# Forward v copies held on chip, a second state buffer in the x tiles, and gate rows spread by DMA

### What does this kernel compute?

```python
sh1, sc1, g1, sh2, sc2, g2 = jnp.split(silu(c) @ w_ada + b_ada, 6, axis=-1)
px = (x * (1 + sc1) + sh1) @ w_in
ya = gmlp_mix(u, v, ...)                       # gelu, head norm, 128x128 mixing
hb = mlstm_chunkwise(q, k, v, ...)             # forward and backward, chunks of 128
#   per chunk:  C = w_old * C + k^T (w_k * v)      (the state scan)
#               h = (q k^T * w) v + q C, divided by max(|den|, .)
y = head_norm(concat(ya, hb)); y[mLSTM half] *= sigmoid(o)
x = layer_norm(ALPHA * x + g1 * (y @ w_out))
f = (silu(gate) * val) @ w_down                # gate, val: conv of x' @ w_up
x = layer_norm(ALPHA * x + g2 * f)
```

### Which lines change?

- Forward v: the staging tile, the store to DRAM and the reload are gone. ScalarE writes each of the 16 weighted copies to a place of its own (`vfw`): behind the state buffers, in the two accumulators of the modulation, and in rows of the modulated x whose tokens are done. The 129th column, the weight itself, is written once for all tiles as `GWb`, and products that took 129 columns take 128 and 1.
- State buffers: the second one lies in the x tiles, so x is loaded after the scan.
- Gate rows: each is stored from its column layout to DRAM (8 values in each of 128 partitions), and read back by a transfer that repeats the row in every partition. The diagonals, the matmuls and their evictions are gone.
- Waits: the first products of the scan no longer wait for the last gMLP tile, and VectorE no longer waits for GpSimd's last normalisation before the scan.

```diff
--- before.py
+++ after.py
@@ -110,7 +110,7 @@
     x1s_d = nc.dram_tensor("x1s", [TOK, D], F32).ap()
     ya_d = nc.dram_tensor("ya_s", [NT, 128, 512], BF16).ap()
     og_d = nc.dram_tensor("og_s", [NT, 128, 512], F32).ap()
-    vws_d = nc.dram_tensor("vw_s", [NT, 128, 516], BF16).ap()
+    g_d = [nc.dram_tensor("g%d_s" % (i + 1), [D], F32).ap() for i in range(2)]
 
     def sb(name, shape, dt=F32):
         return nc.alloc_sbuf_tensor("s_" + name, list(shape), dt)
@@ -160,6 +160,7 @@
     xt = [sb("xt%d" % i, [128, D]) for i in range(2)]
     ktok = ARENA[:, A_KTOK + 16384:A_KTOK + 24576].rearrange("p (a b) -> p a b", a=NT)
     vbw = ARENA[:, A_KTOK + 24576:A_KTOK + 24576 + NT * 516].rearrange("p (a b c) -> p a b c", a=NT, b=4)
+    GWb = sb("gwb", [128, NT, 4], BF16)
     PA = ARENA32[:, A_PA // 2:A_PA // 2 + 5136]
     gsm = sb("gsm", [128, 544])
     mhalf = gsm[:, 400:408]
@@ -223,16 +224,17 @@
     mngT = sb("mngT", [128, 8])
     ln1c = sb("ln1c", [128, 2, 8])
     h2c = sb("h2c", [128, 2, 8])
-    SS = [PA[:, i * 1032:(i + 1) * 1032].rearrange("p (a b) -> p a b", a=8) for i in range(2)]
+    SS = [[PA[:, i * 129:i * 129 + 129] for i in range(8)], [xt[i // 4][:, i % 4 * 129:i % 4 * 129 + 129] for i in range(8)]]
     SB = ARENA[:, 0:NT * 1032].rearrange("p (c a b) -> p c a b", c=NT, a=8)
-    vw = [ARENA[:, A_KTOK:A_KTOK + NT * 516].rearrange("p (a b c) -> p a b c", a=NT, b=4), vbw]
-    vst = [ARENA[:, A_PA + 8224 + i * 516:A_PA + 8740 + i * 516].rearrange("p (a b) -> p a b", a=4) for i in range(3)]
+    vfw = ([ARENA[:, A_PA + 8224 + i * 512:A_PA + 8736 + i * 512] for i in range(4)]
+           + [m.bitcast(BF16)[:, i * 512:(i + 1) * 512] for m in (acc0, m3b) for i in range(2)]
+           + [ARENA[:, A_KTOK + i // 2 * 2048 + i % 2 * 512:A_KTOK + i // 2 * 2048 + i % 2 * 512 + 512] for i in range(8)])
+    vfw = [v.rearrange("p (a b) -> p a b", a=4) for v in vfw]
     w_out = ARENA[:, 16512:24704].rearrange("p (k n) -> p k n", k=8)
     Z0 = (A_KTOK + NT * 516) // 2
     zb = [ARENA32[:, Z0 + i * 1024:Z0 + (i + 1) * 1024] for i in range(3)]
     wst = zb[0:2]
     g1bc = zb[2]
-    diag1 = ARENA32[:, A_TMP // 2:A_TMP // 2 + 1024]
 
     Z2 = A_KTOK // 2 + 8192
     x1a = [ARENA32[:, o:o + 1024] for o in (33896, 34920, 35944, 42600)]
@@ -336,17 +338,14 @@
     s_m3 = sem("mod3_written")
     s_oin = sem("own_edge_and_gate_matmuls")
 
-    s_vwst = [sem("v_forward_%d_stored" % i) for i in range(3)]
-    s_vwl = [sem("v_forward_%d_landed" % i) for i in range(4)]
     s_vwr = sem("v_weighted_backward")
     s_kv = sem("kv_matmuls")
     s_su = sem("state_updated")
     s_Sb = sem("state_cast")
     s_wst = [sem("w_out_rows0_landed"), sem("w_out_rows1_landed")]
     s_wsc = sem("w_out_scaled")
-    s_diag = sem("diag_written")
-    s_bc = sem("row_broadcast_matmuls")
-    s_bce = sem("row_broadcast_written")
+    s_gst = [sem("gate_row%d_stored" % (i + 1)) for i in range(2)]
+    s_gbc = [sem("gate_row%d_spread" % (i + 1)) for i in range(2)]
     s_cols = sem("h2_columns")
 
     s_wdn = sem("w_dn_landed")
@@ -443,14 +442,17 @@
             sp.wait_ge(s_og1, i + 1)
             sp.dma_start(out=og_d[i], in_=og_t[i % 2]).then_inc(s_ogst[i % 2], 16)
 
-        def store_vw(i):
-            sp.wait_ge(s_vev, NSLT + 8 * (i // 2) + 5 + 2 * (i % 2))
-            sp.dma_start(out=vws_d[i], in_=vst[i % 3].rearrange("p a b -> p (a b)")).then_inc(s_vwst[i % 3], 16)
-
+        def store_gate(n, base, done):
+            sp.wait_ge(s_m3, done)
+            sp.dma_start(out=g_d[n].rearrange("(k p) -> p k", p=128), in_=mod[:, base:base + 8, 0], allow_slow_non_contiguous=True).then_inc(s_gst[n], 16)
+
+        def spread_gate(n, dst):
+            sp.wait_ge(s_gst[n], 16)
+            sp.dma_start(out=dst, in_=g_d[n].partition_broadcast(128)).then_inc(s_gbc[n], 16)
+
+        store_gate(0, 16, NM3 // 8)
         for pr in range(NT // 2):
-            store_vw(2 * pr)
             store_og(2 * pr)
-            store_vw(2 * pr + 1)
             store_ya(2 * pr)
             store_og(2 * pr + 1)
             store_ya(2 * pr + 1)
@@ -473,11 +475,7 @@
 
         sp.wait_ge(s_vps, NSLT + 64)
         sp.wait_ge(s_kps, NK0 + 32)
-        for b in range(3):
-            sp.wait_ge(s_vwst[b], 16 * len(range(b, NT, 3)))
-        for j in range(4):
-            sp.dma_start(out=ARENA[:, A_KTOK + 2064 * j:A_KTOK + 2064 * (j + 1)].rearrange("p (a n) -> p a n", a=4),
-                         in_=vws_d[4 * j:4 * j + 4].rearrange("a p n -> p a n")).then_inc(s_vwl[j], 16)
+        spread_gate(0, g1bc)
 
         def load_w_out(k):
             if k >= 2:
@@ -491,7 +489,6 @@
             sp.wait_ge(s_ogst[b], 16 * (NT // 2))
         sp.wait_ge(s_ya, NT)
         for i in range(2):
-            load_x(i)
             load_og(i)
         for k in range(2, 8):
             load_w_out(k)
@@ -499,6 +496,9 @@
         sp.wait_ge(s_kv, 2 * (NT - 1))
         load_y(0)
         load_y(1)
+        sp.wait_ge(s_Sb, NT)
+        load_x(0)
+        load_x(1)
 
         def store_zn(i):
             sp.wait_ge(s_zn, i + 1)
@@ -553,6 +553,8 @@
 
         ffn_load(0)
         ffn_load(1)
+        store_gate(1, 40, 8)
+        spread_gate(1, g2bc)
         for i in range(NT):
             if i + 2 < NT:
                 ffn_load(i + 2)
@@ -878,33 +880,25 @@
             uvo_mm(i1, q0 + 6, VCOL)
             uvo_mm(i1, q0 + 7, 2560)
 
-        def bcast_row(n, dg, bank):
-            pe.wait_ge(s_diag, n + 1)
-            for hlf in range(2):
-                for k4 in range(4):
-                    k = hlf * 4 + k4
-                    mm = pe.matmul(PB[bank + hlf][:, k4 * 128:(k4 + 1) * 128], lhsT=ones, rhs=dg[:, k * 128:(k + 1) * 128], start=True, stop=True)
-            mm.then_inc(s_bc, 1)
-
-
         def kv_mm(j):
             if j >= 2:
                 pe.wait_ge(s_su, 2 * (j - 1))
             for d, c in enumerate((j, NT - 1 - j)):
-                if d == 0:
-                    pe.wait_ge(s_vwl[j // 4], 16)
                 for h in range(4):
-                    mm = pe.matmul(PB[4 * (j % 2) + 2 * d + h // 2][:, (h % 2) * 256:(h % 2) * 256 + 129], lhsT=ktok[:, c, h * 128:(h + 1) * 128], rhs=vw[d][:, c, h, :], start=True, stop=True)
+                    at = PB[4 * (j % 2) + 2 * d + h // 2][:, (h % 2) * 256:(h % 2) * 256 + 129]
+                    if d:
+                        mm = pe.matmul(at, lhsT=ktok[:, c, h * 128:(h + 1) * 128], rhs=vbw[:, c, h, :], start=True, stop=True)
+                    else:
+                        pe.matmul(at[:, 0:128], lhsT=ktok[:, c, h * 128:(h + 1) * 128], rhs=vfw[c][:, h, :], start=True, stop=True)
+                        mm = pe.matmul(at[:, 128:129], lhsT=ktok[:, c, h * 128:(h + 1) * 128], rhs=GWb[:, c, h:h + 1], start=True, stop=True)
                 mm.then_inc(s_kv, 1)
 
-        pe.wait_ge(s_ya, NT)
         pe.wait_ge(s_kto, NT)
         pe.wait_ge(s_vev, NSLT + 64)
+        pe.wait_ge(s_kta, NK0 + 32)
         pe.wait_ge(s_vwr, NT)
-        pe.wait_ge(s_kta, NK0 + 32)
         kv_mm(0)
-        bcast_row(0, diag1, 6)
-        pe.wait_ge(s_bce, 1)
+        pe.wait_ge(s_ya, NT)
         for j in range(1, NT - 1):
             kv_mm(j)
 
@@ -929,9 +923,9 @@
             for d in range(2):
                 for h in range(4):
                     n = d * 4 + h
-                    pe.matmul(PB[5 + d][:, h * 128:(h + 1) * 128], lhsT=Pm[c % 2][d][:, h, :], rhs=vw[d][:, c, h, 0:128], start=True, stop=False)
+                    pe.matmul(PB[5 + d][:, h * 128:(h + 1) * 128], lhsT=Pm[c % 2][d][:, h, :], rhs=vbw[:, c, h, 0:128] if d else vfw[c][:, h, :], start=True, stop=False)
                     pe.matmul(PB[5 + d][:, h * 128:(h + 1) * 128], lhsT=qkT[:, h, cs], rhs=SB[:, c, n, 0:128], start=False, stop=True)
-                    pe.matmul(PB[7][:, n:n + 1], lhsT=Pm[c % 2][d][:, h, :], rhs=vw[d][:, c, h, 128:129], start=True, stop=False)
+                    pe.matmul(PB[7][:, n:n + 1], lhsT=Pm[c % 2][d][:, h, :], rhs=vbw[:, c, h, 128:129] if d else GWb[:, c, h:h + 1], start=True, stop=False)
                     mm = pe.matmul(PB[7][:, n:n + 1], lhsT=qkT[:, h, cs], rhs=SB[:, c, n, 128:129], start=False, stop=True)
             mm.then_inc(s_num, 1)
 
@@ -1023,7 +1017,7 @@
             if q < 4:
                 pe.wait_ge(s_ta, 2 * (NUNIT - 4 + q) + 2)
             elif q == 5:
-                pe.wait_ge(s_bce, 2)
+                pe.wait_ge(s_m3, 8)
             else:
                 pe.wait_ge(s_z2, 1 if q == 4 else q - 4)
             if i == 0:
@@ -1039,8 +1033,6 @@
             for j in range(4):
                 mod3_part(b, PB[0][:, 4 * (b - 6):4 * (b - 6) + 4], j)
         down(0)
-        pe.wait_ge(s_m3, 8)
-        bcast_row(1, zq[2], 0)
         for i in range(1, NT):
             down(i)
 
@@ -1075,6 +1067,7 @@
 
             act.wait_ge(s_gm[3], 1)
             act.activation(out=GW[:, 2, :, :], in_=li, func=AF.Exp)
+            act.activation(out=GWb[:], in_=li[:, :, 0:4], func=AF.Exp)
```

(37 more changed lines are left out.)

### What does the profiler show before the change?

One profiled execution on the slowest core, in us unless ns is written; L12 is line 12 of the kernel. 1 busy time (PEld: TensorE's weight loads), 2 busy tenths in 40 slices (PEclk: granted clock), 3 DMA queues, 4 the chain that ended last, 5 costly groups with the idle time before them and its releaser, 6 DMA issues.

```text
span 1199.3 us, 21217 instructions; the slowest of 8 cores (1187.4 to 1199.3 us)
## 1 busy us (share of the span) xinstructions
PE 1039.3 (87%) x6402; PEld 534.9 (45%) x6402; DVE 838.5 (70%) x1953; ACT 602.0 (50%) x1171; POOL 656.3 (55%) x645
## 2 busy tenths in 40 slices
PE   4787988898889999983368878899999999999995
PEld 0243556455454444443245554344444444444442
DVE  0147666777758787775768884789888887756757
ACT  0054445435445676674838887666566565410000
POOL 1457247008004878775544531688998885345454
PEclk9888798899999999995569999999999999999998
DMA  8989976625100111116215964777788764323332
GB/s 224 225 240 238 227 252 188 211 79 186 45 1 32 41 54 49 46 54 207 79 54 163 231 193 130 191 142 141 137 156 159 147 98 53 88 88 106 128 119 88
DMA packets 114544, 158.59 MB, mean 132 GB/s; under 512 B 51072, under 2 KB 63744, under 8 KB 114432
## 3 DMA queue, kind: packets, MB, share of 16 engines
q1 hardware_dynamic: 60816, 133.51, 35.3%
q0 software_dynamic: 51600, 23.06, 16.1%
q10 hardware_dynamic: 2016, 0.67, 0.3%
HBM read 146.70 MB, written 33.57 MB: 150 GB/s over the span
## 4 chain that ended last, share of the span: by engine, by line
PE 62%; DVE 13%; ACT 7%; issue 6%; DMA 6%; POOL 3%; SPq 2%; DVEq 0%; ACTq 0%; POOLq 0%
PE pball L991 24%; PE pball L1033 11%; PE pball L818 7%; PE pball L730 4%; PE pball L825 3%; DMA s_arena<-ctxfT 3%; PE pball L716 3%; ACT s_arena L1243 2%; SPq L410 1%; PE pball L958 1%; DMA s_arena<-w_ada 1%; DVE s_arena L1500 1%; ACT s_arena L1285 1%; DVE s_arena L1498 1%; DVE s_arena L1710 1%
## 5 line engine op out<-in xcount | busy, mean ns | idle before, releaser
L991 PE MATMUL pball<-s_arena 128*128 128x512 bf16 x1344 | 292.3, 381 | 1.8 <-ACT s_arena L1285 1.8
L991 PEld LDWEIGHTS pball<-s_arena 128*128 128x128 bf16 x1344 | 131.9, 98 | 161.3 <-issue 4.2
L1907 POOL TENSOR_SCALAR s_arena<-s_arena,s_mod 128x512 bf16<-128x512 f32 (+1 forms) x136 | 107.0, 806 | 138.3 <-PE pball L730 68.4
L1033 PE MATMUL pball<-s_arena 128*128 128x512 bf16 x672 | 145.4, 379 | 0.0
L1321 ACT ACTIVATE s_xt<-pball,s_fcb,s_fcw 128x512 f32<-128x512 f32 x112 | 87.1, 782 | 72.7 <-PE pball L991 72.6
L818 PE MATMUL pball<-s_arena 128*128 128x512 bf16 x512 | 117.6, 382 | 2.0 <-DVE s_arena L1650 2.0
L730 PE MATMUL pball<-s_arena 128*128 128x512 bf16 x400 | 116.3, 404 | 0.0
L716 PE MATMUL pball<-s_arena 128*128 128x512 bf16 (+1 forms) x416 | 109.9, 393 | 0.9 <-DVE s_mod L1560 0.9
L2029 POOL TENSOR_TENSOR s_arena<-s_xt 128x512 bf16<-128x512 f32 x56 | 71.6, 1279 | 67.3 <-ACT s_xt L1312 66.9
L1818 DVE SCALAR_TENSOR_TENSOR s_xt<-pball,s_fcw,s_xt 128x504 f32<-128x504 f32 x112 | 81.1, 735 | 36.2 <-ACT s_xt L1321 35.7
L1033 PEld LDWEIGHTS pball<-s_arena 128*128 128x128 bf16 x672 | 65.8, 98 | 78.8
(11 more groups left out here) (278 smaller groups left out, 2128.1 us busy)
## 6 DMA issues: line engine op xcount, KB each, us to landing
s_arena<-xoT SPq DMA_DIRECT2D x12, 2048.0 KB, 13.2
x1s<-s_arena SPq DMA_DIRECT2D x32, 512.0 KB, 4.6
s_arena<-x1s SPq DMA_DIRECT2D x32, 512.0 KB, 6.0
s_arena<-w_up POOLq DMA_DIRECT2D x42, 256.0 KB, 5.0
s_arena<-w_ada SPq DMA_DIRECT2D x4, 2048.0 KB, 26.1
s_arena<-w_ada SPq DMA_DIRECT2D x32, 256.0 KB, 6.9
s_arena<-xT SPq DMA_DIRECT2D x4, 2048.0 KB, 11.7
s_xt<-x SPq DMA_DIRECT2D x16, 512.0 KB, 5.8
```

What stands on the lines that cost most here:

```text
L991: mm = pe.matmul(PB[2 * ((u + 3) % 4) + w], lhsT=w_up[fc % NWU][:, w, k, :], rhs=h2T[:, k, g * 512:(g + 1) * 512], start=(k == 0), stop=(k ...
L1033: mm = pe.matmul(PB[b + hlf], lhsT=gT[fc][:, i * 128:(i + 1) * 128], rhs=w_dn[fc][:, hlf * 512:(hlf + 1) * 512], start=(fc == 0), stop=(fc ...
L1907: ins = pool.tensor_scalar(out=hTs[HB[sl]][:, k, g * W:(g + 1) * W], in0=xin[:, k, :], scalar1=mod[:, 8 + k, vec:vec + 1], scalar2=mod[:, ...
```

### How long did it take before?

| | us |
|---|---|
| median of 3 executions | 1206.11 |
| lowest, highest | 1201.81, 1324.55 |
| profiled execution: its own time | 1200.86 |
| profiled execution: span of the slowest core | 1199.3 |
| spans of the 8 cores | 1187.4 to 1199.3 |

### What happened to the run time?

About level: a run takes 0.49% less time than it did.

| | before | changed |
|---|---|---|
| median of 20 executions, us | 1202.56 | 1198.14 |
| ratio of the times | | 0.9951, 95% interval 0.9936 to 0.9967 |
| profiled execution, its own time, us | 1200.86 | 1192.55 |
| profiled execution, spans of the 8 cores, us | 1187.4 to 1199.3 | 1182.9 to 1191.0 |

The kernel became 0.5% faster, about 6 us, where 18 us were forecast. The medians include disturbed executions, which the ratio leaves out.

A forecast was written before the change was run, and what follows sets the result against it. The prediction took a queue of waits between projection and state scan, not any engine's throughput, as the bound; 16 us there plus 1.8 us of broadcast, about 18 us, gave 1206 to 1188 us, range 1180 to 1200.

The forecast's parts named there:

- the 1.8 us of broadcast: Down projection: TensorE no longer broadcasts the second gate row between the first two tiles, a forecast gain of 1.8 us.
- the scan starts earlier: Between projection and state scan: without reload and broadcast, the scan's second step starts near 541 us, not 557.1; 16 us gained.
- The scan kept its pace: State scan: ScalarE's casts set its pace in both versions, so it does not change; four extra one-column products fit idle TensorE time.
- The scaling of w_out: Before the output matmuls: the first spread row lands near 550 us, scaling ends near 581, before its use at 598; hidden.
- the price of the second row: Down projection: second gate row is back and spread 12 us after 1042; first tile finishes 2 us later, at no cost.
- the strongest way to a slower kernel: Down projection: second row's store takes over 30 us, banks run full, time 1232 us; slower by over 2% given 0.03.
- the fifth: Down projection: the tile at which TensorE first waits for the first tile, 18 us on, so its delay costs nothing.
- The first row's store: Start of the own projection: considered only for w_out's scaling, which waits for the spread row; no loss forecast.

### Why was the prediction wrong, and what was right in it?

**Main cause.** The kernel became 0.5% faster, 6 us, and not 18, because the two gate rows were stored to DRAM in 1,024 pieces of 4 bytes each. The rest of the change gained some 17 us; the first store gave back 4.0 us and the second 7.7 us, which already counts the 1.8 us of broadcast that it saved (means over the 8 cores). The first held up TensorE's work behind it, although nobody waits for that store; the second made the row late, so that TensorE's banks ran full. With the rows stored in 128 pieces of 32 bytes, which puts their values in another order and so gives wrong gates for the same work, the kernel took 0.9857 of the time before, 17 us less. The measured 1198 us lies near the upper end of the stated 1180 to 1200; that is luck, as both losses had been forecast as nothing.

**Right: the scan starts earlier.** The prediction said that the reload of v and the broadcast of the first row stand on the chain between projection and scan, and that without them the scan starts 16 us earlier. From the last q and k projection matmul to the first output matmul it was 61.9 us before and 47.4 after, 14.5 less. With both rows broadcast by TensorE again it was 51.6: 4.2 us are the broadcast, and 10.3 the reload together with the waits that were relaxed. The size was read from one core alone, the slowest, where this stretch was 63.1 us; four others had 60.6 to 61.0. The scan kept its pace: from the second state step to the last it was 34.0 us in both kernels, on the slowest core of each. The scaling of w_out ended at 584 us, where 581 was said, and still before its first use at 601.

**Wrong: the price of the second row.** The step that failed was the estimate, with no row behind it, that the second row is back, spread over all partitions, 12 us after its values are there, so that its way costs nothing. Its store took 15.1 to 26.0 us, and store and spread together 27 to 32. The spread was slow too on the four cores with the quickest stores: 11.5 to 16.5 us, where it took 3.8 to 5.2 on the others and 3.6 to 4.2 behind a store in 32-byte pieces. VectorE multiplies each finished tile by this row as it takes it out of TensorE's banks, so with the row late the banks run full. The prediction had this mechanism as the strongest way to a slower kernel, but it asked for a store over 30 us and gave a time of 1232 us. In fact 27 to 32 us for the whole way were enough for a wait, and they cost far less. TensorE waits for the first tile's bank at its fourth tile (the prediction called it the fifth), some 25.6 us behind the store's issue, and VectorE needs 2.8 us from the landing to the release. So the wait was 4.3 to 9.1 us, 6.9 in the mean. Against it stand 1.8 us of broadcast that are gone. The 2.6 us that are left of the 7.7 went where TensorE came back at a lower granted clock:

```profile
1022.00:1051.00 29.00, 29.00 (x143) 13.95 (x141) 2.58 (x6) 1.93 (x3) 2.54 (x2) 1.00 0.61 74
1051.00:1060.00 9.00, 1.31 (x4) 0.44 (x4) 3.78 (x5) 0.00 (x0) 0.00 (x0) 0.66 0.32 66
1060.00:1100.00 40.00, 40.00 (x177) 17.75 (x176) 31.80 (x41) 3.72 (x13) 30.16 (x12) 0.95 0.41 139
```

(Core 1 of the changed kernel by stretch; the last three numbers are the granted clock, the DMA share and GB/s.) The clock is 1.00 until the wait, 0.66 in the 9 us around it, 0.95 in the 40 us behind. On this core 225 matmuls behind the wait took 51.4 us, where at the pace of the 126 before it (27.36 us) they would have taken 48.9, an estimate: 2.5 us. With this row alone broadcast by TensorE again, the down projection was back at 146.5 us, as before the change, and the kernel took 0.9887 of the time before.

**Wrong: the first row's store was taken as free.** The prediction looked at it only as something that w_out waits for. It is issued at 320 to 329 us, 200 us ahead of its use, and lands after 14.3 and 16.0 us on the two cores whose trace shows it, so nobody waits for it. Yet the stretch of TensorE work behind it, up to the first matmul of the own projection, grew from 21.4 us (21.3 to 21.5) to 25.4 in the mean (22.6 to 27.7). TensorE stood idle for up to 4.2 us at a time, on seven cores with no semaphore to wait for and on the eighth mainly behind a VectorE that had been held up itself (2.4 us). On four cores the granted clock of the stretch was 0.87 to 0.93 in place of 1.00. The transfers that bring instructions took nearly three times their time (1.5 to 1.8% of the 16 DMA engines from 318 to 350 us, against 0.5 to 0.7%). The kernel before with only such a store added, which nobody reads, took 1.0036 of its time (1.0011 to 1.0062) and showed the same idle times; so the store is the cause. That it acts through late instructions is inferred from the idle times and the slower transfers, and the held-up VectorE shows that TensorE's instructions are not all of it. With both rows broadcast by TensorE again the stretch was 21.3 to 21.4 us on every core, and the kernel took 0.9894.

The Trainium skill, in "Runtime: NRT & Kernel Launch", section "Instruction fetch mechanics", says that an engine's instructions come in blocks of 16 KiB by a DMA queue of its own, and that the cost of crossing from one block to the next is mostly hidden. The trace agrees with the first part (three transfers, 0.05 MB, on an instruction queue in the stretch). In the kernel before, the second part fits too, with no idle time over 1 us put down to issue there; behind the store it did not hold, with idle times up to 4.2 us. The Trainium skill, in "DMA: Bandwidth & Descriptors", section "Specifications", says that below 512 B the DMA reads, modifies and writes. No run here shows that border: 32 bytes are below it too, and landed in 1.4 us where 4-byte pieces took 10 to 16. Both kinds of piece lie on the same side of it, so it does not account for the difference.

**Smaller terms.** 1.0 us in the output stage and 1.3 in the up projection were gained without having been forecast; they were not traced to a cause. With both rows broadcast again only 0.4 us of the first was left and nothing of the second. Which part of the chip holds up the instruction transfers also stays open: on the slowest core all packets of the store lie within 3 us of its issue, and it lands after 16.0.

### What carries over to other kernels?

Look at the pieces of a transfer and not only at its bytes: a 4 KB store in 1,024 pieces of 4 bytes took 10 to 16 us in a quiet stretch and 15 to 26 among other loads, while 4 KB in 128 pieces of 32 bytes took 1.4 and 6 to 11. A transfer that nobody waits for is not free either, as it can hold up the engines' instructions; look for idle times put down to issue behind it. When work is moved off an engine onto a queue, price the whole round trip from the slowest similar row and compare it with the time at which the engine's banks run full.

### What was not expected of the hardware?

- Behind a DRAM store in 1,024 pieces of 4 bytes the transfers of instructions are slower: on one core their share of the DMA engines went from 0.6% to 1.7% in the same 32 us, and TensorE lost 4.0 us in the mean of the changed kernel, up to 10.7 on one core of the run that added only this store.
- The store's cost is not in its packets as the trace counts them: 1.6% of 16 engines in 32 us is 8 us of engine time in all, 0.5 us on each engine by this estimate, for a landing after 16 us.
- A wait of 4 to 9 us in TensorE's work at full clock was followed by a lower granted clock (0.66 and then 0.95 on one core), and some 2.6 us more were lost behind it in the mean, an estimate from the stages.
